# Engine orders of a hybrid RWKV-7, block attention and PEER step written out anew, with weights packed in 8 KB runs

### What is the reference?

```python
p = rms_norm(x, norm_g) @ w_in              # RWKV rows and q, k, v
r_out, s_fin, _ = rwkv_group(...)           # 8 heads, state update token by token
a_out = moba_prompt(q, k, v)                # prompt: one block of 256, causal
# samples: block means of all cached keys pick 3 of 8 blocks, then attention over them
kmean = jnp.mean(cache_k[pt_full].reshape(bd, n_full, MOBA_BLOCK, h, dh), axis=2)
...
h = x + jnp.concatenate([r_out, a_out], -1) @ w_out
# PEER: 8 heads, product keys 128 x 128, top 16 of each half, top 16 of their sums
q = rms_norm(h) @ w_pq
s = jnp.einsum('nhpd,pkd->nhpk', q, sub_keys)
sv, si = lax.top_k(s, 16)
comb = sv[:, :, 0, :, None] + sv[:, :, 1, None, :]
cs, ci = lax.top_k(comb, 16)
idx = e1 * 128 + e2                         # 128 experts of each token
act = gelu(einsum('cd,chkd->chk', xc, expert_u[ic]))
f = einsum('chk,chkd->cd', gc * act, expert_v[ic])
y = rms_norm(h + f)
```

### What was edited?

All three lists, and a fourth for the plain transfers (`TRANSFERS`), are written out for the whole program. TensorE and ScalarE: the exponentials of the decay have entries of their own right behind the key sums; the samples' projections come before tile 0's; the key products (`cache` 0 to 31) lie in tile 0's level steps; attention units 2 to 5 come before the first gathers; the value products (`cache` 32 and up) lie before, among and after them. VectorE: the same, with the attention steps between those of tile 0's ranking. Transfers: page loads go by halves of a unit, and loads of weights lie at other places among them. `w_in`, `w_out` and `w_pq` are packed outside the kernel so that a block of 256 columns is 8 KB in one run on each partition; before, it was 8 runs of 1 KB. Some scratch regions move, and tile 0's norm gain has a load and a place of its own.

```diff
--- before.py
+++ after.py
 ORDER = [
-    ("S", 2), ("cache", 32, 0), ("cache", 32, 1), ("cache", 33, 0), ("cache", 33, 1), ("cache", 34, 0),
-    ("cache", 34, 1), ("cache", 35, 0), ("cache", 35, 1), ("cache", 36, 0), ("cache", 36, 1), ("cache", 37, 0),
...
+    ("pT", 9), ("pT", 10), ("pT", 11), ("dec", 0), ("dec", 1), ("dec", 2), ("dec", 3), ("aaa", 0), ("aaa", 1),
+    ("aaa", 2), ("aaa", 3), ("gate", 0), ("gate", 1), ("gate", 2), ("gate", 3), ("ss", 0), ("ss", 1), ("ss", 2),
+    ("ss", 3), ("exp1",), ("kksqrt",), ("qkv", 0, 2), ("qkv", 1, 2), ("qkv", 2, 2), ("qkv", 0, 0), ("qkv", 1, 0),
+    ("bon", 0), ("bon", 1), ("bon", 2), ("bon", 3), ("qkT", 2, 0), ("qkT", 2, 1), ("exp2",), ("qkv", 2, 0),
+    ("cache", 0, 0), ("cache", 0, 1), ("nat", 0, 0), ("nat", 0, 1), ("nat", 0, 2), ("nat", 0, 3), ("A", 0, 0, 0),
+    ("A", 0, 0, 1), ("A", 0, 0, 2), ("A", 0, 1, 0), ("A", 0, 1, 1), ("A", 0, 1, 2), ("own",), ("qkT", 0, 0),
+    ("qkT", 0, 1), ("G", 0), ("S", 0), ("aexp", 0), ("qkv", 0, 1), ("PT", 0), ("qkv", 1, 1), ("PV", 0), ("S", 1),
+    ("aexp", 1), ("qkv", 2, 1), ("PT", 1), ("PV", 1), ("P", 0, 1, 0), ("P", 0, 1, 1), ("cache", 1, 0),
...
+    ("cache", 30, 0), ("cache", 30, 1), ("cache", 31, 0), ("hrms", 0), ("cache", 31, 1), ("S", 2), ("xfT", 0, 0),
+    ("xfT", 0, 1), ("aexp", 2), ("qT", 0, 0), ("qT", 0, 1), ("PT", 2), ("sc", 0, 0), ("sexp",), ("qT", 0, 2),
+    ("qT", 0, 3), ("PV", 2), ("sc", 0, 1), ("qT", 0, 4), ("qT", 0, 5), ("S", 3), ("sc", 0, 2), ("aexp", 3),
+    ("qT", 0, 6), ("PTs", 0), ("PTs", 1), ("PTs", 2), ("PTs", 3), ("poD",), ("qT", 0, 7), ("cache", 32, 0),
+    ("cache", 32, 1), ("cache", 33, 0), ("cache", 33, 1), ("cache", 34, 0), ("cache", 34, 1), ("cache", 35, 0),
+    ("cache", 35, 1), ("sc", 0, 3), ("cache", 36, 0), ("cache", 36, 1), ("PT", 3), ("cache", 37, 0), ("PV", 3),
...
+    ("gexp", 0), ("PT", 5), ("cache", 46, 0), ("PV", 5), ("cache", 46, 1), ("cache", 47, 0), ("cache", 47, 1),
+    ("cache", 48, 0), ("cache", 48, 1), ("cache", 49, 0), ("cache", 49, 1), ("cache", 50, 0), ("vI", 0),
+    ("cache", 50, 1), ("cache", 51, 0), ("sE", 0, 0), ("sE", 0, 1), ("cache", 51, 1), ("sE", 0, 2), ("cache", 52, 0),
+    ("sE", 0, 3), ("cache", 52, 1), ("sE", 1, 0), ("cache", 53, 0), ("cache", 53, 1), ("cache", 54, 0),
+    ("cache", 54, 1), ("sE", 1, 1), ("cache", 55, 0), ("cache", 55, 1), ("cache", 56, 0), ("vW", 0, 0),
...
 STEPS = [
-    (0, "spread_copy", "vI", 0), (11, "state_0", 0), (12, "state_0", 1), (12, "state_0", 2), (13, "state_0", 3),
-    (14, "att_a", 2), (15, "att_b", 2), (16, "state_1", 0), (16, "weigh", 0, 0), (19, "state_1", 1),
...
+    (0, "scan"), (0, "kk_clamp", 0), (0, "kk_clamp", 1), (0, "kk_clamp", 2), (0, "kk_clamp", 3), (0, "kk_unit"),
+    (0, "key_gain"), (0, "rk_product"), (0, "rope", 2), (0, "bonus", 0), (0, "bonus", 1), (0, "bonus", 2),
+    (0, "bonus", 3), (0, "z_tilde"), (0, "qkT_copy", 2, 0), (0, "qkT_copy", 2, 1), (0, "queries_spread"),
+    (0, "tildes"), (0, "rope", 0), (0, "a_matrix", 0, 0, 0), (0, "a_matrix", 0, 0, 1), (0, "a_matrix", 0, 0, 2),
+    (0, "a_matrix", 0, 1, 0), (0, "a_matrix", 0, 1, 1), (0, "a_matrix", 0, 1, 2), (0, "qkT_copy", 0, 0),
...
+    (0, "y_mean", 0), (0, "y_var", 0), (0, "y_out", 0), (0, "residual", 0, 0), (0, "residual", 0, 1), (0, "norm", 0),
+    (0, "att_a", 2), (0, "xfT_copy", 0, 0), (0, "xfT_copy", 0, 1), (0, "att_b", 2), (0, "x_copy", 0),
+    (0, "sample_scores"), (0, "rank_halves", 0, 0), (0, "att_c", 2), (0, "rank_halves", 0, 1), (0, "sample_softmax"),
+    (0, "att_a", 3), (0, "rank_halves", 0, 2), (0, "att_b", 3), (0, "rank_halves", 0, 3), (0, "att_c", 3),
+    (0, "att_a", 4), (0, "sums", 0), (0, "att_b", 4), (0, "rank_sums", 0, 0), (0, "att_c", 4), (0, "att_a", 5),
+    (0, "rank_sums", 0, 4), (0, "att_b", 5), (0, "route_gate", 0), (0, "route_pick", 0, 0), (0, "att_c", 5),
+    (0, "route_pick", 0, 1), (0, "route_end", 0), (0, "spread_copy", "vI", 0), (1, "state_0", 0), (1, "state_0", 1),
+    (3, "state_0", 2), (5, "state_0", 3), (6, "state_1", 0), (13, "state_1", 1), (17, "weigh", 0, 0),
+    (20, "state_1", 2), (20, "spread", 0, 0), (29, "state_1", 3), (32, "state_2", 0), (32, "weigh", 0, 1),
...
+TRANSFERS = [
+    ("pages", 0, 0), ("pages", 0, 1), ("w", 11), ("w", 12), ("w", 10), ("shift",), ("kv", 2), ("x", 0), ("gain", 0),
+    ("kv", 0), ("w", 13), ("w", 14), ("w", 15), ("w", 16), ("pages", 1, 0), ("pages", 1, 1), ("pages", 2, 0),
+    ("pages", 2, 1), ("pages", 3, 0), ("pages", 3, 1), ("pages", 4, 0), ("pages", 4, 1), ("pages", 5, 0),
...
+    ("pages", 29, 1), ("pages", 30, 0), ("pages", 30, 1), ("pages", 31, 0), ("pages", 31, 1), ("pages", 32, 0),
+    ("w", 17), ("w", 18), ("w", 19), ("w", 20), ("kv", 1), ("pages", 32, 1), ("pages", 33, 0), ("pages", 33, 1),
+    ("pages", 34, 0), ("pages", 34, 1), ("gain", 1), ("w", 21), ("w", 22), ("w", 23), ("w", 24), ("pages", 35, 0),
+    ("pages", 35, 1), ("pages", 36, 0), ("pages", 36, 1), ("pages", 37, 0), ("pages", 37, 1), ("pages", 38, 0),
+    ("pages", 38, 1), ("pages", 39, 0), ("pages", 39, 1), ("pages", 40, 0), ("pages", 40, 1), ("pages", 41, 0),
...
+    return ORDER
...
-                sp.dma_start(wslot[W_SLOT[n]], A[name].rearrange("(c p) n -> p c n", p=P)[:, :, c0:c0 + 256])\
+                sp.dma_start(wslot[W_SLOT[n]].rearrange("p c n -> p (c n)"), A[name][c0 // 256])\
                     .then_inc(w_in_sem[W_SLOT[n]], 16)
 
-            def load_unit(n):
+            def load_pages(n, hf):
 
                 b, g = (n % 8, n // 8) if n < 32 else ((n - 32) // 4, n % 4)
-                for j in range(4):
-                    if n in (1, 2) and j == 0:
-                        filled(sp, ("qkv", 2, 1))
-                    elif n > 2 and j % 2 == 0:
-                        sp.wait_ge(cache_used, 2 * (n - 3) + j // 2 + 1)
+                if n in (1, 2) and hf == 0:
+                    filled(sp, last_use({1: 11, 2: 12}[n]))
+                elif n > 2:
+                    sp.wait_ge(cache_used, 2 * (n - 3) + hf + 1)
+                for j in (2 * hf, 2 * hf + 1):
                     k = sp.value_load(pg[0:1, b * NPAGE + 4 * g + j:b * NPAGE + 4 * g + j + 1], min_val=0, max_val=N_POOL - 1)
                     sp.dma_start(page(n, j), A["cache_k" if n < 32 else "cache_v"][bass.ds(k, 1)].rearrange("a p n -> p (a n)"))\
...
+            transfers = {"w": load_w, "pages": load_pages, "kv": store_kv, "shift": store_shift, "x": load_x,
+                         "gain": load_gain, "state": load_state, "states": store_states, "sout": store_state,
+                         "y": store_y}
+            for name, *args in TRANSFERS:
+                transfers[name](*args)
...
-                if x == ("qkT", 0, 0):
-
+                if k == "exp1":
                     act.wait_ge(cum_ready, 1)
                     ta.activation(WC[:, :, :], F_C[:, :, CHUNK - 1:SEQ:CHUNK], ACT.Exp)
                     ta.activation(sw[:, :, :], F_logw[:, :, SEQ:T], ACT.Exp)
-                    ta.activation(F_E[:, :, 0:SEQ], F_E[:, :, 0:SEQ], ACT.Exp).then_inc(exp1, 1)
+                    ta.activation(F_X, F_X, ACT.Exp).then_inc(exp1, 1)
+                if k == "exp2":
                     act.wait_ge(cum_ready, 2)
                     ta.activation(F_logw[:, :, 0:SEQ], F_C[:, :, 0:SEQ], ACT.Exp, scale=-1.0)
-                    ta.activation(F_E[:, :, 0:SEQ], F_C[:, :, 0:SEQ], ACT.Exp).then_inc(exp2, 1)
-                if k == "aexp" or x in (("PT", 0), ("PT", 1)):
+                    ta.activation(F_X, F_C[:, :, 0:SEQ], ACT.Exp).then_inc(exp2, 1)
...
-                if x == ("qT", 0, 5):
+                if k == "sexp":
                     act.wait_ge(s_max, 1)
...
+            def scan():
+                for p in range(4):
+                    i = tv.tensor_tensor_scan(F_C[:, p, 0:SEQ], C("scan", SEQ), F_logw[:, p, 0:SEQ], 0.0, ALU.mult, ALU.add)
+                L(i)
+                tt_(F_X, F_C[:, :, 0:SEQ], F_logw[:, :, 0:SEQ], ALU.subtract).then_inc(cum_ready, 1)
...
-                dve.wait_ge(gain_in, 16)
+                dve.wait_ge(gain_in if t else gain0_in, 16)
                 dve.wait_ge(h_sq, TURN[t])
...
+    def packed(w):
+
+        return w.reshape(KC, P, -1, 256).transpose(2, 1, 0, 3).reshape(-1, P, KC * 256)
+
...
-        "w_in": x["w_in"][0], "w_out": x["w_out"][0], "w_pq": x["w_pq"][0],
+        "w_in": packed(x["w_in"][0]), "w_out": packed(x["w_out"][0]), "w_pq": packed(x["w_pq"][0]),
...
```

More of the change, by code:

```diff
@@ L152 @@
[L152 to L156, removed]
@@ new lines @@
+    ("cache", 14, 0), ("TZ", 0, 0), ("cache", 14, 1), ("TZ", 0, 1), ("cache", 15, 0), ("A", 0, 0, 3),
+    ("cache", 15, 1), ("A", 0, 0, 4), ("cache", 16, 0), ("A", 0, 1, 3), ("cache", 16, 1), ("A", 0, 1, 4),
+    ("cache", 17, 0), ("U", 0), ("ys", 0), ("cache", 17, 1), ("dS", 0), ("cache", 18, 0), ("cache", 18, 1),
+    ("qkT", 1, 1), ("cache", 19, 0), ("U", 1), ("ys", 1), ("cache", 19, 1), ("dS", 1), ("cache", 20, 0),
```

(147 more changed lines are left out.)

364 lines of the change are left out of this document (123 added, 241 removed), and 48 rows, old and new, of tables (ORDER, STEPS).

### What does the profiler show before the change?

One profiled execution on the slowest core, in us unless ns is written; L12 is line 12 of the kernel. 1 busy time (PEld: TensorE's weight loads), 2 busy tenths in 40 slices (PEclk: granted clock), 3 DMA queues, 4 the chain that ended last, 5 costly groups with the idle time before them and its releaser, 6 DMA issues.

```text
span 1308.2 us, 16586 instructions
## 1 busy us (share of the span) xinstructions
PE 815.6 (62%) x5936; PEld 494.2 (38%) x5936; DVE 718.1 (55%) x1624; ACT 119.6 (9%) x230; POOL 527.2 (40%) x542
## 2 busy tenths in 40 slices
PE   5989598896865436776876675735313333333775
PEld 4875476665662113353655345601100000000211
DVE  2225322223459249677875634598798777644511
ACT  2130201110110001120110010000100000000001
POOL 0000011000000234166774614277777777777653
PEclk9989779887986556786986887856756655566668
DMA  9420278773915999999997969799999999999976
GB/s 328 134 94 17 58 225 269 247 228 111 324 55 169 338 385 397 351 369 401 358 375 264 362 224 355 268 396 373 400 409 410 395 409 381 384 410 409 410 264 270
DMA packets 154978, 393.31 MB, mean 301 GB/s; under 512 B 14433, under 2 KB 52450, under 8 KB 154642
## 3 DMA queue, kind: packets, MB, share of 16 engines
q0 software_dynamic: 76032, 276.86, 54.5%
q1 hardware_dynamic: 78866, 115.40, 26.9%
HBM read 388.80 MB, written 3.41 MB: 300 GB/s over the span
## 4 chain that ended last, share of the span: by engine, by line
PE 35%; DMA 21%; POOL 19%; issue 9%; DVE 7%; SPq 6%; ACT 2%; POOLq 0%; DVEq 0%; ACTq 0%
POOL ring L1219 19%; PE pR L678 7%; DMA ring<-in_expert_v,idx 7%; PE pS L781 5%; PE pR L670 4%; DMA ring<-in_cache_v 3%; PE pR L1000 3%; DMA ring<-in_expert_u,idx 3%; SPq L546 3%; SPq L547 3%; PE pS L753 2%; DMA xT<-in_w_out 2%; PE pR L1029 2%; PE pR L864 2%; DMA cache<-in_w_pq 1%
## 5 line engine op out<-in xcount | busy, mean ns | idle before, releaser
L1219 POOL DMA_INDIRECT ring<-in_expert_u,idx x256 | 251.0, 980 | 409.6 <-DVEq L1625 189.8
L1716 DVE CUSTOM_DVE_ANT_0 ring<-ring,pS 128x1024 f32<-128x1024 f32 x256 | 305.8, 1219 | 123.3 <-DMA ring<-in_expert_u,idx 118.8
L781 PE MATMUL pS<-ring,hx 128*32 128x512 f32 x1024 | 193.4, 889 | 224.0 <-DMA ring<-in_expert_v,idx 223.9
L1219 POOL DMA_INDIRECT ring<-in_expert_v,idx x256 | 248.4, 970 | 121.0 <-issue 75.8
L781 PEld LDWEIGHTS pS<-ring,hx 128*32 128x32 f32 x1024 | 39.1, 141 | 342.2 <-issue 340.5
L1198 POOL TENSOR_TENSOR amr<-amr,const 128x512 f32<-128x512 f32 x10 | 12.7, 1269 | 228.6 <-DVEq L1367 171.3
L760 PE MATMUL pS<-ring,hx 128*2 128x128 f32 x672 | 37.4, 363 | 47.0 <-DMA ring<-in_cache_v 46.9
L678 PE MATMUL pR<-ring,xT 128*128 128x256 f32 (+1 forms) x288 | 65.1, 387 | 0.0
L678 PEld LDWEIGHTS pR<-ring,xT 128*128 128x128 f32 (+1 forms) x288 | 46.0, 161 | 18.9 <-issue 1.3
L670 PE MATMUL pR<-xT,ring 128*128 128x264 f32 x224 | 51.7, 395 | 1.0 <-DVE xT L1255 1.0
L1395 DVE TENSOR_TENSOR amr<-amr,pR 128x512 f32<-128x512 f32 x40 | 26.4, 683 | 40.5 <-PE pR L864 40.5
(11 more groups left out here) (308 smaller groups left out, 1203.1 us busy)
## 6 DMA issues: line engine op xcount, KB each, us to landing
ring<-in_cache_k SPq DMA_DIRECT2D x84, 256.0 KB, 3.1
ring<-in_cache_v SPq DMA_DIRECT2D x84, 256.0 KB, 6.6
ring<-in_w_in SPq DMA_DIRECT2D x13, 1024.0 KB, 5.9
cache<-in_cache_k SPq DMA_DIRECT2D x44, 256.0 KB, 3.1
cache<-in_cache_v SPq DMA_DIRECT2D x44, 256.0 KB, 7.3
ring<-in_w_pq SPq DMA_DIRECT2D x8, 1024.0 KB, 9.8
ring<-in_w_out SPq DMA_DIRECT2D x4, 1024.0 KB, 7.7
ring<-in_expert_u,idx POOLq DMA_INDIRECT x256, 7.6
```

The costliest lines, as they stand in the source:

```text
L781: i = mm(pS[32 * j:32 * j + 32, 1024 + hf * 512:1536 + hf * 512], wT(t, k // 4)[:, k % 4, j, :], row[:, hf * 512:(hf + 1) * 512], start=k ...
L1219: tg.indirect_dma_start(ring[:, s, :], None, A["expert_u"] if kind in ("u", "su") else A["expert_v"], bass.IndirectOffsetOnAxis(ap=ids[:, ...
L1716: tv.tensor_tensor_reduce(out=row, in0=row, in1=pS[:, 0:D_MODEL], scale=1.0, scalar=0.0, op0=ALU.mult, op1=ALU.add, accum_out=actv[:, n:n ...
```

### How long did it take before?

| what | value |
|---|---|
| median of 3 runs | 1306.01 us (1304.15 to 1314.71) |
| profiled execution, its span | 1310.08 us, 1308.2 us |
| busy: PE, DVE, POOL, ACT | 815.6, 718.1, 527.2, 119.6 us |
| moved by DMA | 393.31 MB, mean 301 GB/s |
| of it gathers (queue q0) | 276.86 MB |
| moved in the first 13 of 40 slices (to 425 us) | about 74 MB (their GB/s summed, times 32.7 us) |
| packets under 2 KB, under 8 KB, all | 52450, 154642, 154978 |
| VectorE work of one attention unit, tile 1 | about 3.2 us (copy 0.42, mask 0.41, maximum 0.69, product 0.72, two output copies of 0.28, small ones) |
| mean granted TensorE clock | 0.745 of full speed |

### What did the forecast say?

The prediction took a chain with often idle DMA to bound the kernel until the first gather, and transfers after it: 407 us + 312 MB / 0.372 = 1246 us, range 1212 to 1284 us; faster by over 1% at 0.93.

### Faster or slower?

Faster: a run takes 5.0% less time than it did.

The changed kernel takes 1244.71 us (median of 4 runs, 1239.74 to 1247.02) against 1308.58 us (1304.15 to 1314.71) of the kernel before beside it: a ratio of 0.9504, 95% interval 0.9452 to 0.9555. The forecast was 1246 us.

A forecast was written before the change was run, and what follows sets the result against it.

The forecast's parts named there:

- a first gather at 407 us: End of the chain before the gathers: first gather forecast near 431 - 22 - 15 + 13 = 407 us.
- The end follows the start of the gathers, and the bytes still to move then.: Whole kernel: transfers bind it after the first gather at 431.5 us, so gather start and remaining bytes set its end.
- The bytes: At the first gather: some 7 MB more of values already in, leaving about 312 MB to move.
- The front up to tile 0's residual: Before the gathers: earlier decay exponentials, later remaining projections and page 0 needing only the samples' queries save 22 us.
- The earlier load of the first query weights: Before the first gather: the w_pq load, waited for 8.24 us behind page issue, moves ahead of those pages, saving 15 us.
- The attention steps between residual and first gather: Four attention units, about 3.2 us of VectorE each, move from among the gathers to before ranking's end, costing 13 us.
- The rate: Behind the first gather: 8 KB runs for w_out and w_pq lift the mean to 372 GB/s in place of 362.
- half of 35 us: In 700 to 840 us: 35 us lost to w_out and w_pq waits; 8 KB runs should regain half.
- The strongest way to slower: Inside the ranking: attention steps waiting on TensorE and ScalarE turns, first gather 450 us, no better rate after, 1325 us.

### Why was the prediction right, and where its terms were not?

**The time and the direction** were right: 1246 us was forecast and 1244.7 measured. Part of that is luck. The forecast was a sum, a first gather at 407 us plus 312 MB at 372 GB/s (839 us), and it holds two errors that cancel: the first gather came at 422.9 us, 16 us later than put, and the part behind it took 819.8 us, 19 us less.

**The main cause of the gain** is the packing of the weights, nearly half of it: 8 KB runs took 30.7 us off the kernel with the old orders of the engines (1310.8 to 1280.1 us), and cost 29.7 us when taken out of the new ones (1244.7 to 1274.4 us). The new orders give the other 36 us, in two parts of about the same size. The new front, with 8 KB runs in both kernels and the attention and state steps among the gathers in both, brought the first gather from 426.4 to 408.6 us and the time from 1280.1 to 1262.3 us, 18 us. Attention units 2 to 5 and the samples' state steps, moved from among the gathers to their new places, let the first gather come 14.3 us later and still took 18 us off, as the part behind it is 33.3 us shorter. Taken together most of the gain shows behind the first gather: that part shrank by 56.9 of the span's 65.5 us, GpSimd's waits for a free place in the gather ring fell from 187.3 to 132.2 us, and 8 MB less were left to move.

**"The end follows the start of the gathers, and the bytes still to move then."** This holds only while the rate behind the start stays the same. The bytes were forecast well: 312 MB against 310. Work moved across the first gather changes the rate too: with attention and state steps among the gathers 550 to 650 us moved 314 to 318 GB/s, with them in the new places 399 to 409. The prediction counted the attention steps as a pure cost. They gave back more behind the first gather than they cost ahead of it, 33.3 us against 14.3. Of the 33.3 about 11 are the 4 MB that had to be moved behind a gather that started earlier (an estimate, at 378 GB/s), and the rest is rate. This is the step that was wrong in kind. How much of it belongs to the attention steps and how much to the state steps stays open.

**The front up to tile 0's residual, forecast 22 us shorter,** measured 24.5: the residual's last step started at 306.7 us instead of 331.2. In a kernel that is the same up to there, with only the later weights in 1 KB runs, it started at 310.1 us, so the front gave 21 to 24.5 us. The size was right, and the exponentials no longer wait behind the projections. With tile 1's projections moved ahead of the RWKV products the kernel took 1245.8 us: standing later, in the gaps of the softmax turns, they cost nothing that this move could win back.

**The earlier load of the first query weights, forecast to save 15 us,** saved next to nothing of the start. This is the term that put the first gather too early. With attention units 2 to 5 kept out of this stretch, it is 98.5 us from residual to first gather, against 100.3 in the kernel before and 96.2 in the old orders with 8 KB runs. The time up to the ranking's first maximum does fall in that run, from 44.9 to 20.4 us, since the load is in early and the new order scores after each pair of query products where the old one ran all eight (17 us) first. But the ranking then waits in turn: VectorE idles 25.1 us for key scores, 15.3 of them for the last, which stand behind value products whose pages are still to land. In the kernel before it waited 5.4 us for scores, once. The forecast put this wait at nothing.

**The attention steps between residual and first gather, forecast to cost 13 us,** cost 15 to 18. With them it is 116.2 us from residual to first gather (113.3 in the kernel with the later weights in 1 KB runs), without them 98.5. They bring about 10 us of vector work and 14.8 us of idle time for their own products; in exchange the waits for key scores shrink from 25.1 to 16.0 us, as the steps fill part of them. Moving the last scores ahead of the value products cut that wait from 14.0 to 4.6 us and raised the next to 11.1; the time did not move (1244.3 us). The three terms give 24.5 + 1.8 - 17.7 = 8.6 us, the measured shift of the first gather, where 24 were forecast. They rest on one profiled execution of each kernel.

**The rate, forecast to rise from 362 to 372 GB/s,** came to 378. The step was from "half of 35 us", 17.5 us, in the stretch of tile 1's residual and queries; over 312 MB the 10 GB/s are worth 23 us, somewhat more than that half. The packing is worth 21 to 23 us behind the first gather. With only the weights of tile 1 and the samples (12 of the 37 MB) in 1 KB runs again the kernel took 1264.4 us, 19.7 more. The mechanism, small pieces against gathered rows, is seen in the trace: in 24 us 2080 weight packets of 1 KB went beside 1865 gather packets, and GpSimd then found no free slot for 24.8 us, until TensorE had caught up with the projection. What was missing is the share that the moved attention and state steps have in the rate.

**The strongest way to slower** was put as attention steps that wait on turns between engines inside the ranking and hold the first gather back to 450 us, 43 us later than forecast. The mechanism is there, but at 15 to 18 us, and the rate behind the gathers did rise.

### What carries over to other kernels?

A gather stream through a ring is held up by the in-order lists that empty the ring. Here it paid to move work that needs no gathered row ahead of it, even though the first gather came 14.3 us later, and the waits for a free slot told of the gain where the first gather did not. A plain load that shares the DMA engines with gathers of large rows should not come in much smaller runs: against rows of 4 KB, runs of 8 KB beat runs of 1 KB by 30 us; no length between was tried. A wait that is taken away ahead of a chain can come back inside it, so look at what the next step waits for. When a forecast is a sum, look at each term again even when the total is right; here two misses of 16 and 19 us hid each other.

### What did the runs show of the hardware that was not expected?

- Two queues on the same DMA engines shared by packets, not by bytes, when both had work: 1865 to 2080 in 24 us. Two 1 MB loads in 1 KB runs took 24 us under gathers at 367 GB/s; in 8 KB runs they took some 12.5 us together, and the waits for the first were 8 to 9 us.
- SyncE issued a page of 256 KB (an address read from SBUF, then the transfer) in about 1.1 us: 124 key pages from 167 to 307 us. The key stretches of the changed kernel moved 233 to 234 GB/s at a DMA share of 0.76 to 0.78; once the gathers run beside such pages, 381 to 400 GB/s are moved. Whether a second issuing queue would lift it was not tried.

The changed kernel's windows over the key products:

```profile
196.00:230.00 34.00, 27.34 (x256) 18.54 (x256) 8.26 (x12) 3.58 (x6) 3.81 (x3) 1.00 0.78 234
230.00:262.00 32.00, 30.79 (x212) 22.04 (x208) 7.45 (x11) 3.09 (x7) 0.00 (x0) 0.68 0.77 233
262.00:294.00 32.00, 25.19 (x210) 17.00 (x209) 12.80 (x17) 2.78 (x4) 0.00 (x0) 0.89 0.76 233
```
